# Moving a convolution one step earlier in the schedule of a hybrid encoder

### Which function is being tuned?

```python
def _conformer_conv(a, gate, w_dw, b_dw, ln_g, ln_b):
    u = a.astype(jnp.float32) * jax.nn.sigmoid(gate.astype(jnp.float32))
    u = lax.conv_general_dilated(u, w_dw.astype(jnp.float32)[:, None, :], window_strides=(1,),
                                 padding=[(CONV_WIDTH // 2, CONV_WIDTH // 2)],
                                 dimension_numbers=('NWC', 'WIO', 'NWC'),
                                 feature_group_count=CONV_DIM) + b_dw.astype(jnp.float32)
    mu = jnp.mean(u, axis=-1, keepdims=True)
    var = jnp.mean(jnp.square(u - mu), axis=-1, keepdims=True)
    u = (u - mu) * lax.rsqrt(var + EPS) * ln_g.astype(jnp.float32) + ln_b.astype(jnp.float32)
    return jax.nn.silu(u)
```

### Which lines change?

The convolution's work is given to other steps, on all three engines; nothing is added or taken away.

| step i | before | after |
|---|---|---|
| -2 | projections 0 | projections 0, 1 |
| -1 | projections 1, values 0 | values 0, projections 2 |
| 0 | projections 2, values 1, projections 3 | taps 0, values 1 with statistics 0, projections 3 |
| 1 | taps 0, values 2 with statistics 0 | taps 1, values 2 with statistics 1 |
| 2 | taps 1, values 3 with statistics 1, taps 2 | taps 2, values 3 with statistics 2, taps 3 |
| 3 | statistics 2, taps 3, statistics 3 | statistics 3 |

```diff
             def step(l, i):            # TensorE
...
-                if i == -1:
-                    conv_proj(l, 1, 0)
-                elif i == 0:
-                    conv_proj(l, 2, 0)
-                elif i == 1:
-                    taps(l, 0)
-                elif i == 2:
-                    taps(l, 1)
-                elif i == 3:
-                    conv_mean(l, 2)
+                if 0 <= i <= 2:
+                    taps(l, i)
+                if i == 3:
+                    conv_mean(l, 3)
                 output(l, i - 4)
                 query(l, i + 2)
                 if i == 3:
-                    conv_sqs(l, 2)
+                    conv_sqs(l, 3)
...
                     load_sum(l, 1)
+                    conv_proj(l, 1, 0)
+                    conv_proj(l, 1, 1)
                 elif i == -1:
-                    conv_proj(l, 1, 1)
                     for t in range(4):
                         values(l, 0, t)
                     load_sum(l, 2)
-                elif i == 0:
+                    conv_proj(l, 2, 0)
                     conv_proj(l, 2, 1)
-                    for t in range(4):
-                        values(l, 1, t)
-                    load_sum(l, 3)
-                    conv_proj(l, 3, 0)
-                    conv_proj(l, 3, 1)
-                elif 1 <= i <= 2:
+                elif 0 <= i <= 2:
                     values(l, i + 1, 0)
                     values(l, i + 1, 1)
-                    conv_mean(l, i - 1)
+                    conv_mean(l, i)
                     values(l, i + 1, 2)
-                    conv_sqs(l, i - 1)
+                    conv_sqs(l, i)
                     values(l, i + 1, 3)
-                    if i == 2:
-                        taps(l, 2)
-                elif i == 3:
-                    taps(l, 3)
-                    conv_mean(l, 3)
-                    conv_sqs(l, 3)
+                    if i == 0:
+                        load_sum(l, 3)
+                        conv_proj(l, 3, 0)
+                        conv_proj(l, 3, 1)
+                    elif i == 2:
+                        taps(l, 3)
...
             def step(l, i):            # ScalarE
...
+                elif 0 <= i <= 2:
+                    values(l, i + 1, 0)
+                    conv_rstd(l, i)
+                    values(l, i + 1, 2)
+                    if i == 0 and l == 0:
+                        load_squares(3)
+                        load_rstd(3)
+                    conv_swish(l, i)
                     if i == 0:
                         glu(l, 3, 0)
                         glu(l, 3, 1)
-                elif 1 <= i <= 2:
-                    values(l, i + 1, 0)
-                    conv_rstd(l, i - 1)
-                    values(l, i + 1, 2)
-                    conv_swish(l, i - 1)
-                    if i == 2:
-                        conv_out(l, 2)
-                elif i == 3:
-                    conv_rstd(l, 3)
-                    conv_swish(l, 3)
+                    elif i == 2:
+                        conv_out(l, 3)
```

More of the change, by code:

```diff
@@ L333, in nsum @@
                 return [("nsum", b)] if l == 0 else []
[L335 to L341, removed]
+            found = nsum(0) + conv(0, 0) + conv(0, 1) + nsum(1) + conv(1, 0) + conv(1, 1)
+            found += [("v", 0, t) for t in range(4)] + nsum(2) + conv(2, 0) + conv(2, 1)
+            found += tap(0) + [("v", 1, 0), ("v", 1, 1), ("mean", 0), ("v", 1, 2), ("sqs", 0), ("v", 1, 3)]
+            found += nsum(3) + conv(3, 0) + conv(3, 1)
+            found += tap(1) + [("v", 2, 0), ("v", 2, 1), ("mean", 1), ("v", 2, 2), ("sqs", 1), ("v", 2, 3)]
+            found += tap(2) + [("v", 3, 0), ("v", 3, 1), ("mean", 2), ("v", 3, 2), ("sqs", 2), ("v", 3, 3)]
+            found += tap(3) + [("mean", 3), ("sqs", 3)]
             return found
@@ L1361, in step @@
                 if i == 3:
-                    conv_rstd(l, 2)
+                    conv_rstd(l, 3)
                 if i >= 16:
@@ L1370, in step @@
                 if i == 3:
-                    conv_swish(l, 2)
-                    conv_out(l, 3)
-                elif 1 <= i <= 2:
-                    conv_out(l, i - 1)
+                    conv_swish(l, 3)
+                elif 0 <= i <= 2:
+                    conv_out(l, i)
                 query_exp(l, i + 2)
@@ L1379, in step @@
                 query_rest(l, i + 2)
-                if -2 <= i <= 0:
-                    glu(l, i + 2, 0)
+                if i == -2:
+                    glu(l, 0, 0)
                 bound_ln(l, "B", i - 2, BBf, ENB)
@@ L1385, in step @@
                 scale_down(l, "A", i + 2, CA, ENA)
-                if -2 <= i <= 0:
-                    glu(l, i + 2, 1)
-                    if i > -2:
-                        values(l, i + 1, 0)
+                if i == -2:
+                    glu(l, 0, 1)
                     if l == 0:
-                        load_squares(i + 3)
-                        load_rstd(i + 3)
-                    if i > -2:
-                        values(l, i + 1, 2)
+                        load_squares(1)
+                        load_rstd(1)
+                    glu(l, 1, 0)
+                    glu(l, 1, 1)
+                elif i == -1:
+                    values(l, 0, 0)
+                    if l == 0:
+                        load_squares(2)
+                        load_rstd(2)
+                    values(l, 0, 2)
+                    glu(l, 2, 0)
+                    glu(l, 2, 1)
+                elif 0 <= i <= 2:
+                    values(l, i + 1, 0)
[5 more added lines that the diff above has]
+                    conv_swish(l, i)
                     if i == 0:
@@ L1731, in step @@
                 if i == 3:
-                    conv_stats(l, 2)
+                    conv_stats(l, 3)
                 queries_forward(l, i)
@@ L1735, in step @@
                 state(l, "A", i, 3)
-                if 1 <= i <= 2:
-                    conv_acc(l, i - 1)
+                if 0 <= i <= 2:
+                    conv_acc(l, i)
                 turned(l, i + 1)
                 if i == 3:
-                    conv_scale(l, 2)
+                    conv_scale(l, 3)
                 scan(l, "A", i + 2, BA, CA)
                 if i == 3:
-                    conv_mix(l, 2)
-                    conv_acc(l, 3)
+                    conv_mix(l, 3)
                 query(l, i + 2)
[L1746 to L1750, removed]
-                    if l == 0:
-                        load_h(i + 3)
-                    if i > -2:
-                        values(l, i + 1, 3)
+                if i == -2:
+                    glu(l, 0, 0)
+                    glu(l, 0, 1)
+                    if l == 0:
+                        load_h(1)
+                    glu(l, 1, 0)
+                    glu(l, 1, 1)
+                elif i == -1:
+                    values(l, 0, 1)
+                    if l == 0:
+                        load_h(2)
+                    values(l, 0, 3)
+                    glu(l, 2, 0)
+                    glu(l, 2, 1)
+                elif 0 <= i <= 2:
+                    values(l, i + 1, 1)
+                    conv_stats(l, i)
+                    values(l, i + 1, 3)
+                    conv_scale(l, i)
+                    if i == 0 and l == 0:
+                        load_h(3)
+                    conv_mix(l, i)
                     if i == 0:
@@ L1757, in step @@
                         glu(l, 3, 1)
[L1758 to L1769, removed]
+                    elif i == 2:
+                        conv_acc(l, 3)
                 masked(l, i - 3)
```

### Where does the old version spend its time?

How to read it: one execution, slowest core, us unless ns; L and a number is a source line. 1 busy time by engine, 2 the same in 40 slices (tenths; PEclk the granted TensorE clock), 3 DMA queues, 4 the chain that set the end, 5 groups by cost and what they waited for, 6 DMA issues and landing times.

```text
span 2044.9 us, 30743 instructions; the slowest of 8 cores (2034.3 to 2044.9 us)
## 1 busy us (share of the span) xinstructions
PE 1778.9 (87%) x10556; PEld 839.1 (41%) x10556; DVE 871.9 (43%) x1588; ACT 815.2 (40%) x1514; POOL 450.7 (22%) x588
## 2 busy tenths in 40 slices
PE   2587698778999999999978768778899999999996
PEld 1233344353444444444434334435444444444442
DVE  1335799447542111322143678843765221123113
ACT  2445787447321111311145588844753111131111
POOL 1011488420000000000022369964000000000000
PEclk9789899899999999999989989979899999999998
DMA  8223011171223356343544201114420543456443
GB/s 195 74 59 59 1 22 22 31 164 24 83 42 69 69 107 137 69 76 69 128 88 100 45 1 22 22 30 114 74 83 1 84 81 59 82 114 128 70 71 96
DMA packets 52663, 146.51 MB, mean 72 GB/s; under 512 B 5024, under 2 KB 15520, under 8 KB 50464
## 3 DMA queue, kind: packets, MB, share of 16 engines
q0 software_dynamic: 26000, 89.29, 25.6%
q1 hardware_dynamic: 26512, 55.26, 9.0%
HBM read 214.91 MB, written 18.91 MB: 114 GB/s over the span
## 4 chain that ended last, share of the span: by engine, by line
PE 70%; DVE 9%; issue 8%; ACT 7%; POOL 4%; DMA 2%; DVEq 0%; ACTq 0%; SPq 0%; POOLq 0%
PE ps L690 39%; PE ps L1135 15%; PE ps L1081 5%; ACT SCR L1156 5%; PE ps L724 3%; DVE hT L1515 2%; ACT mixT L1156 2%; PE ps L1019 2%; PE ps L1057 2%; POOL SCR L494 1%; DVE SCR L1512 1%; PE ps L1059 1%; DMA lbc<-lbraw 1%; DVE SCR L1515 1%; DVE mixT L1515 1%
## 5 line engine op out<-in xcount | busy, mean ns | idle before, releaser
L690 PE MATMUL ps<-hT,WB 128*128 128x512 bf16 x4352 | 989.1, 386 | 65.1 <-DVE hT L1515 22.6
L690 PEld LDWEIGHTS ps<-hT,WB 128*128 128x128 bf16 x4352 | 423.1, 99 | 587.5 <-issue 116.0
L1156 ACT ACTIVATE SCR<-ps 128x512 f32<-128x512 f32 (+8 forms) x588 | 304.1, 533 | 624.4 <-PE ps L690 557.1
L1512 DVE TENSOR_TENSOR SCR<-SCR,ps 128x512 bf16<-128x512 f32 x176 | 121.1, 688 | 461.2 <-ACT SCR L1156 461.2
L1135 PE MATMUL ps<-SCR,WB 128*128 128x512 bf16 x1408 | 313.0, 379 | 0.0
L1156 ACT ACTIVATE SCR<-XT 128x512 bf16<-128x512 f32 x144 | 89.2, 628 | 357.2 <-DVE XT L1512 353.3
L1156 ACT ACTIVATE SCR<-SCR 128x512 f32<-128x512 f32 (+2 forms) x344 | 214.2, 643 | 31.7 <-POOL SCR L539 7.4
L1512 DVE TENSOR_TENSOR XT<-XT,ps 128x512 f32<-128x512 f32 x128 | 88.0, 688 | 316.6 <-PE ps L1135 268.1
L1135 PEld LDWEIGHTS ps<-SCR,WB 128*128 128x128 bf16 x1408 | 137.8, 98 | 166.1
L516 POOL DMA_DIRECT2D WB<-w_gu x44 | 31.5, 716 | 763.8 <-PE ps L690 672.6
L1081 PE MATMUL ps<-mixT,SCR 128*128 128x512 bf16 x512 | 120.3, 379 | 0.0
(11 more groups left out here) (115 smaller groups left out, 1616.4 us busy)
## 6 DMA issues: line engine op xcount, KB each, us to landing
WB<-w_gu POOLq DMA_DIRECT2D x44, 1024.0 KB, 8.6
WB<-w_dn POOLq DMA_DIRECT2D x32, 704.0 KB, 6.7
WB<-w_in POOLq DMA_DIRECT2D x14, 1024.0 KB, 8.9
mixT<-glu SPq DMA_DIRECT2D x32, 270.0 KB, 5.0
XT<-x SPq DMA_DIRECT2D x8, 1024.0 KB, 11.5
x_mid<-XT SPq DMA_DIRECT2D x32, 256.0 KB, 3.8
XT<-x_mid SPq DMA_DIRECT2D x8, 1024.0 KB, 9.8
out<-XT SPq DMA_DIRECT2D x32, 256.0 KB, 2.4
```

The costliest lines, as they stand in the source:

```text
L690: last = eng.matmul(bank[0:n, :], w[:, kc, c0:c0 + n], hT[:, kc, tb(blk)], start=kc == 0, stop=kc == KC - 1)
L1156: return eng.activation(out=out, in_=in_, func=func, **kw)
L1512: return eng.tensor_tensor(out=out, in0=a, in1=b, op=op)
```

### How long did it take before?

| | before |
|---|---|
| time, median of 3 runs | 2049.33 us (2049.28 to 2050.59) |
| the profiled execution | 2046.46 us, span 2044.9 us |
| TensorE (PE) busy | 1778.9 us, 87% |
| VectorE (DVE) busy | 871.9 us, 43% |
| ScalarE (ACT) busy | 815.2 us, 40% |
| GpSimd (POOL) busy | 450.7 us, 22% |
| chain that ended last | PE 70%, DVE 9%, issue 8%, ACT 7%, POOL 4%, DMA 2% |
| share of PE in that chain on the projection helper L690 | 39% of the span |

### What was predicted before the run?

It took steps one to six as bound by TensorE mixed with a serial ScalarE-VectorE exchange. First layer -11 - 8 + 4 = -15, second -11 - 8 + 4 + 4 = -11, together -26 us: 2023 us, range 2011 to 2037.

### Did it help?

Change in run time: -0.86%.

| | before | after |
|---|---|---|
| time, median of 4 runs | 2049.31 us | 2032.47 us |
| the profiled execution | 2046.46 us, span 2044.9 us | 2030.43 us, span 2028.9 us |
| TensorE (PE) busy | 1778.9 us | 1776.1 us |
| ScalarE (ACT) busy | 815.2 us | 814.4 us |
| chain that ended last | PE 70%, DVE 9%, issue 8%, ACT 7% | PE 71%, DVE 8%, issue 7%, ACT 6% |

The ratio is 0.9914, with a 95% interval of 0.9895 to 0.9934: about 17 us faster.

The account below looks back on a forecast made before the run.

Parts of the forecast that it names:

- The sixth step, -11 us per layer: Sixth step, each layer: block 3's ScalarE-VectorE exchange leaves; of 15.5 us about 4.2 us of work remain, about 11 us go.
- The waits of the values for the gated unit's bank, -8 us per layer: Early steps, each layer: projections one step earlier remove most of two 5 us TensorE waits for a gated unit's bank, 8 us.
- Block 0's taps and sums in the third step, +4.4 us per layer: Third step, each layer: block 0's taps and statistics, moved there, cost TensorE about 4.4 us of matmuls.
- forecast -4: Layer 1 ahead of the sixth step's forward gate: -8 us for bank waits, +4 us for block 0's matmuls.
- forecast 0: Layer 2, same stretch: -8 us for bank waits, +4 for block 0's matmuls, +4 for the last gated units.
- The gated units behind the exchange, +4 us in layer 2: Layer 2: the last gated units wait on ScalarE behind block 0's exchange in the third step, costing 4 us.
- In the first layer this hides: Layer 1: the last gated units' delay costs nothing, hidden in the wait for block 3's normed input, 121.36 to 132.39.
- The strongest way to slower: Third step: late tap inputs cost TensorE some 8 us, gates delayed 10 us in both layers; near 2058 us; slower 0.06.

### Why was the prediction right in direction and range, and too large in size?

The prediction was 2023 us in a range of 2011 to 2037; measured were 2032.47. Of the 26 us that it summed up, 17 came. That the time lies in the range is in part luck, as one of its large terms was three times too large.

**Main cause of the measured gain.** Before, the sixth step of each layer held the statistics of two convolution blocks one behind the other, and TensorE stood for the second of these rounds. From the sixth step's forward gate projection to the seventh step's scores, the first of the layer, the change saved 13.2 and 12.9 us in the two layers (mean of the eight cores). With the same round left out of the kernel before and nothing else moved (zeros stand for its output), this stretch was 14.0 and 14.6 us shorter, and the kernel took 2031.64 us against 2049.08; the change, which moves the round out, took 2032.47 against 2049.31. That the times agree so well is in part chance: up to the eighth step's scores the kernel without the round gained 23.0 us in the two layers together, the change 15.9, and the former lost more again far behind them, for a cause that is open.

**The sixth step, -11 us per layer: near in size, wrong in what makes it.** The prediction read it as the exchange between ScalarE and VectorE up to the seventh step's first gate. With the whole round left out of the kernel before, it took 11.9 and 11.1 us less from the sixth step's start to the eighth step's scores (mean of the eight cores). The change gave 10.9 and 9.4 us from the sixth step's forward gate to there, but only 7.1 and 6.2 us from that step's start, as TensorE on core 2 now stands 6.28 us for ScalarE ahead of this gate, where it stood 3.17 and 2.82. And the price lies elsewhere: with ScalarE's eight functions of that exchange left out alone, the kernel before took 2043.62 us in one run, 7.4 us less, and the first scores came no earlier: 25.7 and 26.5 us behind the forward gate. They wait for PSUM banks that block 3's sums hold until VectorE has made the variance. So most of the price lies ahead of the variance (ScalarE's shift and squares, VectorE's cast, the query between, the sums), and 3 to 4 us behind it. How the part ahead divides among these was not taken apart. That TensorE stood behind finished taps, and that they cost nothing there, held: with block 3's taps moved alone the ratio was 1.0014 (0.9996 to 1.0032).

**The waits of the values for the gated unit's bank, -8 us per layer: the step that failed.** The prediction took 5.0 us between two rows of the chain of waits for a stand of TensorE. The chain follows what ended last, here through ScalarE and VectorE; TensorE ran 16 projection matmuls at the same time and stood 1.33 us at the first wait and 1.40 us at the second, in both layers. Both waits went, for 2.7 us in each layer, not 8. The Trainium skill, "Perfetto Trace Analysis", section "Optimization Strategy", says to look for the gaps between slices on the engine to be made faster; by that rule the size would have been read right, and this trace agrees: TensorE was busy 55.03 of the 58.71 us in which the prediction looked for 8 us, and so could not have given more than 3.7 us. The 5.3 us per layer by which the term was too large make 10.6 us, more than the 9 us by which the sum was off.

**Block 0's taps and sums in the third step, +4.4 us per layer: right**, 3.64 us of taps and about 0.9 us of sums, and with the bank waits so small they were not paid for. From the layer's first projection to the sixth step's forward gate it came out +2.4 us in layer 1 (forecast -4) and +2.1 us in layer 2 (forecast 0), as means of the eight cores; on core 2 +4.45 and +1.04.

**The gated units behind the exchange, +4 us in layer 2: too large.** TensorE stood 1.00 us for them at the fourth step's taps. This made up for part of the error above.

**"In the first layer this hides" in the wait for block 3's normed input: wrong.** That wait grew from 11.0 to 13.3 us. The squares on which it rests stand on ScalarE behind block 0's variance, for which ScalarE stood 3.99 us. With the squares put ahead, the wait was 11.9 us; the kernel's ratio to before stayed at 0.9918 against 0.9914, so in the whole time this is too small to be seen.

**Not in the prediction: the forward gates.** In the kernel before TensorE stood twice in each layer, 2.75 to 3.13 us, for a values bank that VectorE freed only behind its statistics. The change put VectorE's copy ahead, and these stands went. But TensorE then stood 5.59 and 6.28 us for ScalarE ahead of the forward gates of the fifth and the sixth step, where it had stood 2.03 to 3.17 us.

**Not in the prediction: what the seventh step gives back.** From the seventh step's scores to the eighth's the two layers took 1.5 and 3.3 us longer on core 2 (2.3 and 3.5 in the mean of the cores). TensorE stands 5.62 us in layer 2 for a query that ScalarE reaches only after block 3's swish. With that block's round left out as a whole the stand is there too (5.83 us), then behind block 2's swish: in both kernels it belongs to the one round that is left in the step.

**The strongest way to slower**, tap inputs that come too late from memory in the third step, did not come: in both layers the third step's taps started right behind the gate projection, with no idle time ahead of them.

### What carries over to other kernels?

- The time between two rows of the chain of waits is a price only if the limiting engine was idle in it. Read that engine's own timeline for the same microseconds before putting the number in a sum.
- When a serial round across engines is moved out of a step, look for the resource that it holds (here four PSUM banks) and for who waits on that, not only at the round's last instruction. Leaving the round out of the old kernel prices the whole at once (here 11 to 12 us per layer up to the eighth step's scores); leaving out ScalarE's part alone showed that it is 3 to 4 us of that. Read the price from the stretch and not only from the whole time, which held other differences of 5 us.
- When a waiting function is put ahead of independent ones in an engine's order of work, they inherit the wait: here eight squares stood behind a wait of 3.99 us that they did not need.
- Ending one wait of the limiting engine can lengthen the next one: 5.5 us of waits for VectorE went in layer 2, and the waits for ScalarE behind them grew by 7.0 us.

### What did the runs show of the hardware?

Where TensorE stood for long, the work behind it was dearer. Eight projection matmuls in a busy stretch of the kernel before took 1.89 us at a granted clock of 1.00, the level of 2.4 GHz. Eight such matmuls in the kernel after, behind a stand of 6.28 us, took 3.57 us, at a granted clock of 0.50, the level of 1.2 GHz. Over longer stretches the mean lies between: 0.75 in the kernel before from the forward gate of layer 2's sixth step to the first scores, and 0.97 in the layer's first three steps. The Trainium skill, "TensorE: Matmul & The Clock Gate", Part 1, section "What's actually happening", describes it so: the array is throttled by default and activity releases it; the trace agrees in these rows.

What it means for a change: with the squares put ahead, block 3's projections in layer 1 began 1.5 us earlier, but the next step only 0.7 us. The 32 projections took 9.98 us at a mean clock of 0.70, behind a stand of 8.16 us, instead of 9.27 us at 0.75, behind 7.22 us.
